# Own-token and output projections from unsplit fp32 weights, on alternating halves of TensorE's array

### What does this kernel compute?

```python
def hybrid_mixer(h, w_in, idx_k_g, idx_k_b, attn_norm_g, lower_bound, hgrn_norm_g, w_out):
    proj = jnp.einsum('btd,de->bte', h, w_in)
    aq, ak, av, ag, iq, ik, iw, hq, hf, hi, hg = split_columns(proj)
    o_attn = sparse_attention(aq, ak, av, iq, ik, iw, idx_k_g, idx_k_b)
    o_attn = rms_norm(o_attn, attn_norm_g) * jax.nn.silu(ag)
    o_hgrn = rms_norm(hgrn2(hq, hf, hi, lower_bound), hgrn_norm_g).reshape(B, T, HGRN_WIDTH)
    o_hgrn = o_hgrn * jax.nn.silu(hg)
    mixed = jnp.concatenate([o_attn, o_hgrn], axis=-1)
    return jnp.einsum('bte,ed->btd', mixed, w_out)
```

### What does the change do?

For the groups in `OWN_ONLY` and `OUT` the weights are no longer split, 28 chunks in all: their matmul reads the loaded float32 weights, with a float32 stationary operand of 64 columns. Even contraction steps write rows 0 to 63 of the result, odd ones rows 64 to 127, which are added later as before. The own tokens of `hi` and `av` keep the split form. PE_PLAN and SP_PLAN are unchanged; from the other plans only the removed steps are taken out.

```diff
+UNSPLIT = OWN_ONLY + OUT
...
-        hT_own = sb("hT_own", [P, KC, 2 * OWN], F32R)
+        hT_pair = sb("hT_pair", [P, KC, 2 * OWN], F32R)
+        hT_own = sb("hT_own", [P, KC, OWN])
...
                 if kind == "hT":
                     k = step[1]
                     hhi.wait(dve, k)
+                    dve.tensor_scalar(hT_own[:, k, :], xT[:, k, OWN0:NT], gain_x[:, k:k + 1], None, ALU.mult).then_inc(s_own, 1)
+                    dve.wait_ge(s_own, keys(ON_DVE, "hT").index(k) + 1)
...
-                elif kind == "mix":
-                    half = step[1]
-                    tr.wait_freed(act, ("mixHT",) if half else ("mixAT",))
...
-                    act.activation(mixT[:, 4 * half:4 * half + 4, 0:OWN], mixed[:, half, :, :], ACT.Copy).then_inc(mixhi.sem, 1)
...
-                elif kind == "mixlow":
...
+                c = chunk_of(g, k)
                 if g in OUT:
                     if k in (0, KC // 2):
-                        mixlo.wait(pe, 1 if k == 0 else 0)
-                elif g in OWN_ONLY or i == OWNT:
-                    once("ownT", lambda: pe.wait_ge(s_ownT, 2))
+                        tr.wait_freed(pe, ("mixHT",) if k == 0 else ("mixAT",))
+                elif g in OWN_ONLY:
+                    once(("own", k), lambda: pe.wait_ge(s_own, keys(ON_DVE, "hT").index(k) + 1))
+                elif i == OWNT:
+                    once("pair", lambda: pe.wait_ge(s_pair, 2))
                 else:
                     once(("hhi", k), lambda: hhi.wait(pe, k))
-                c = chunk_of(g, k)
-                once(("whi", c), lambda: whi.wait(pe, c))
+                if g in UNSPLIT:
+                    once(("raw", c), lambda: pe.wait_ge(s_loaded[RAW_SLOT[c]], 16 * (RAW_TURN[c] + 1)))
+                else:
+                    once(("whi", c), lambda: whi.wait(pe, c))
...
+                b = bank(banks(u), u)
+                if g in UNSPLIT:
+                    a = mixed[:, row_chunk(g, k) // 4, row_chunk(g, k) % 4, :] if g in OUT else hT_own[:, k, :]
+                    side = SIDES[k % 2][1]
+                    ins = pe.matmul(b[side, :], a, raw(c)[:, w], start=k < 2, stop=k >= KC - 2)
+                    if last:
+                        ins.then_inc(banks(u).sem, 1)
+                    return ins, c
...
-                    a = (mixT if g in OUT else hT_own)[:, row_chunk(g, k), :]
+                    a = hT_pair[:, k, :]
                     pe.matmul(b, a, m_hi, start=first, stop=False)
                     w_low()
                     ins = pe.matmul(b, a, m_lo, start=False, stop=last)
```

More of the change, by code:

```diff
@@ L123 @@
 ACT_PLAN = """
[L124 to L133, removed]
@@ L134 @@
-probT 3, high o0 2, high o0 1, attn, out ag, high o1 2, qT ag, mix 0, high o1 3, low 0, low 1, final 0, final 1
+hT 0, high hi 0, high hi 1, high hi 2, hT 1, hT 2, high ikw 0, hT 3, hT 4, high hi 3, norm 4, high hi 4, hT 5
+norm 3, hT 6, hT 7, norm 0, norm 1, R 0, out hi 1, norm 2, out hi 4, high hf 2, high hf 0, out hi 0, out hi 3
+R 1, high hf 1, out iq, high hf 3, out hi 2, ikT, floor, qT iq, kiT, high ak 1, index 0, index 1, high ak 0
+spread 0, index 2, index 3, summed, spread 1, high ak 2, spread 2, spread 3, out hq, qT hq, logs, kdT 0, kdT 1
@@ L135 @@
+kdT 2, high ak 3, kdT 3, decays, high av 0, qexp, out ak 0 0, S, out ak 0 1, high av 1, out ak 1 0, out ak 1 1
+high av 2, kswap 0, out aq, out ak 2 0, out ak 2 1, hout, ksplit 0, qT aq, out ak 3 0, biases, out ak 3 1
+ksplit 1, high av 3, kswap 1, out av 0, ksplit 2, out av 1, ksplit 3, score 0, score 1, score 2, score 3, out hg
+qT hg, probT 0, probT_own, out av 2, probT 1, out av 4, probT 2, out av 3, probT 3, attn, out ag, qT ag, low 0
+low 1, final 0, final 1
 """
 DVE_PLAN = """
-lo hi 0, hT 0, hT 1, lo hi 1, lo hi 2, hT 2, hT 3, lo hi 3, hT 4, hT 5, lo hi 4, hT 6, hT 7, lo iq 2, lo ikw 0
@@ L138 @@
[L138 to L147, removed]
@@ L148 @@
-final 1
+lo hi 0, hT 0, hT 1, lo hi 1, lo hi 2, hT 2, hT 3, lo hi 3, hT 4, hT 5, lo hi 4, hT 6, hT 7, lo ikw 0, own hi
+floor, lo hf 1, lo hf 2, lo hf 0, rope iq, lo hf 3, ikmul, ikvar, qT iq, iktwo, mulf 0 1, kiT, floor2, index 0
+mulf 0 0, lo ak 0, mulf 1 0, gate 0, mulf 1 1, index 1, index 2, index 3, summed, mulf 2 0, find 0, gate 1
+take 0, mulf 2 1, find 1, take 1, find 2, mulf 3 0, take 2, mulf 3 1, gate 2, gate 3, qT hq, find 3, sums
+take 3, decays, lo ak 3, find 4, take 4, find 5, take 5, gated 0, gated 1, find 6, gated 2, take 6, find 7
@@ L149 @@
+gated 3, gated 4, take 7, piece 0, find 8, piece 1, piece 2, take 8, find 9, piece 3, gated 5, take 9, piece 4
+lo av 0, find 10, piece 5, take 10, find 11, piece 6, qinf, take 11, find 12, take 12, find 13, take 13, rope aq
+find 14, take 14, find 15, take 15, krope 0, ksplit 0, biases, krope 1, qT aq, ksplit 1, score 0, krope 2
+ksplit 2, krope 3, score 1, ksplit 3, score 2, score 3, hnorm, qT hg, mix 1, own av, attn, asum, qT ag, mix 0
+final 0, final 1
 """
 POOL_PLAN = """
-floor, lo iq 3, norm 4, ownT, norm 3, norm 0, norm 1, norm 2, ikrs, lo ak 1, lo ak 2, lo aq 1, lo av 1, kzero
@@ L152 @@
-rotations, krope 0, lo av 2, krope 1, hnorm, lo av 3, krope 2, krope 3, lo ag 0, asum, final 0, final 1
+floor, norm 4, ownT, norm 3, norm 0, norm 1, norm 2, ikrs, lo ak 1, lo ak 2, lo av 1, kzero, rotations, krope 0
+lo av 2, krope 1, hnorm, lo av 3, krope 2, krope 3, asum, final 0, final 1
 """
@@ L203, with slots_of @@
     LAST_USE[chunk_of(proj_step[1], proj_step[4])] = at
-def slots_of(count):
+def slots_of(count, chunks):
     held, slot, turn, former = [None] * count, {}, {}, {}
-    for c in CHUNKS:
+    for c in chunks:
         i = min(range(count), key=lambda j: (-1 if held[j] is None else LAST_USE[held[j]], j))
@@ L214, in slots_of @@
     return slot, turn, former
-RAW_SLOT, RAW_TURN, RAW_FORMER = slots_of(LOADED)
-HIGH_SLOT, HIGH_TURN, HIGH_FORMER = slots_of(SPLIT)
+RAW_SLOT, RAW_TURN, RAW_FORMER = slots_of(LOADED, CHUNKS)
+HIGH_SLOT, HIGH_TURN, HIGH_FORMER = slots_of(SPLIT, [c for c in CHUNKS if c[0] not in UNSPLIT])
 FIRST = [c for c in CHUNKS if len(CHUNK_KS[c[0]][c[1]]) == 1]
@@ L340, in hymba_layer @@
             S = sb("S", [P, GH, GK], where=r)
-        with ExitStack() as r:
-            mixT = sb("mixT", [P, KC, 2 * OWN], F32R, where=r)
         region1 = sb("region1", [P, 4 * D])
@@ L411, in hymba_layer @@
         hlo = signal("s_hlo", keys(ON_DVE, "hT"))
-        s_ownT, s_rot = sem("s_ownT"), sem("s_rot")
+        s_own, s_pair, s_rot = sem("s_own"), sem("s_pair"), sem("s_rot")
         copied = signal("s_copied", [s[1] for s in of(ON_ACT, "out") if s[1] in BY_TOKEN and s[2] == OWNT])
@@ L427, in hymba_layer @@
         s_gateH, s_gateA = sem("s_gateH"), sem("s_gateA")
-        mixhi = signal("s_mixhi", keys(ON_ACT, "mix"))
-        mixlo = signal("s_mixlo", keys(ON_DVE, "mixlow"))
         s_lowsum, s_bias, s_bias2 = sem("s_lowsum"), sem("s_bias"), sem("s_bias2")
@@ L606, in _ @@
                     own = slice(OWN0, NT)
-                    pool.tensor_copy(hT_own[:, :, 0:OWN], hT_hi[:, :, own]).then_inc(s_ownT, 1)
-                    pool.tensor_copy(hT_own[:, :, OWN:P], hT_lo[:, :, own]).then_inc(s_ownT, 1)
+                    pool.tensor_copy(hT_pair[:, :, 0:OWN], hT_hi[:, :, own]).then_inc(s_pair, 1)
+                    pool.tensor_copy(hT_pair[:, :, OWN:P], hT_lo[:, :, own]).then_inc(s_pair, 1)
                 elif kind == "rotations":
@@ L812, in _ @@
                     act.activation(k_hi[:, j, :], k_raw[:, j, :], ACT.Copy).then_inc(k_high.sem, 1)
-                elif kind == "mix":
-                    half = step[1]
-                    tr.wait_freed(act, ("mixHT",) if half else ("mixAT",))
-                    if not half:
-                        act.wait_ge(s_on, 1)
-                    mi.wait_full(act, ("hout",))
-                    act.activation(mixT[:, 4 * half:4 * half + 4, 0:OWN], mixed[:, half, :, :], ACT.Copy).then_inc(mixhi.sem, 1)
                 elif kind == "biases":
@@ L1195, in project @@
                 w = slice(kq * w, (kq + 1) * w)
+                b = bank(banks(u), u)
[6 more added lines that the diff above has]
+                    return ins, c
                 m_hi, m_lo = high_part(c)[:, w], low_part(c)[:, w]
-                b = bank(banks(u), u)
                 if g == "ikw":
```

### What did one profiled run look like?

How to read it: one execution, slowest core, us unless ns; L and a number is a source line. 1 busy time by engine, 2 the same in 40 slices (tenths; PEclk the granted TensorE clock), 3 DMA queues, 4 the chain that set the end, 5 groups by cost and what they waited for, 6 DMA issues and landing times.

```text
span 196.8 us, 2887 instructions; the slowest of 8 cores (194.1 to 196.8 us)
## 1 busy us (share of the span) xinstructions
PE 172.0 (87%) x1032; PEld 145.3 (74%) x1032; DVE 137.8 (70%) x238; ACT 105.9 (54%) x164; POOL 44.5 (23%) x46
## 2 busy tenths in 40 slices
PE   0079998999699999995999999999999999998940
PEld 0047776777499889984999898798887887797730
DVE  0064363252989999989999959998559769278861
ACT  2087485839852535485792413079414966784351
POOL 4004108000020500040050293912370004001020
PEclk9999999999999999997599999999999999999996
DMA  6799999597960420559130322234500755576002
GB/s 158 241 297 245 231 364 309 171 320 273 257 210 2 129 84 3 201 170 342 39 107 0 110 108 47 87 104 139 202 14 3 245 182 213 169 189 180 0 0 53
DMA packets 10877, 30.50 MB, mean 155 GB/s; under 512 B 2208, under 2 KB 2784, under 8 KB 10864
## 3 DMA queue, kind: packets, MB, share of 16 engines
q1 hardware_dynamic: 10736, 30.06, 49.6%
q10 hardware_dynamic: 128, 0.27, 0.8%
HBM read 29.79 MB, written 0.26 MB: 153 GB/s over the span
## 4 chain that ended last, share of the span: by engine, by line
PE 60%; DMA 14%; DVE 9%; issue 5%; SPq 5%; ACT 3%; POOL 1%; POOLq 0%; DVEq 0%; ACTq 0%
PE psum L1164 12%; PE psum L1167 11%; PE psum L1170 11%; DMA x_t<-tokens 8%; DMA w_raw<-w_chunks 6%; PE psum L1212 6%; PE psum L1214 6%; SPq L528 5%; PE psum L1160 4%; DVE w_lo L513 3%; PE psum L1304 2%; PE psum L1290 2%; PE psum L1341 2%; PE psum L1259 2%; DVE small L920 1%
## 5 line engine op out<-in xcount | busy, mean ns | idle before, releaser
L513 DVE TENSOR_TENSOR w_lo<-w_raw,w_hi 128x1024 fp32r<-128x1024 f32 (+2 forms) x38 | 46.0, 1229 | 26.6 <-ACT w_hi L683 26.6
L683 ACT ACTIVATE w_hi<-w_raw 128x1024 fp32r<-128x1024 f32 (+2 forms) x46 | 46.1, 1026 | 17.3 <-DMA w_raw<-w_chunks 8.3
L1164 PE MATMUL psum<-hT_hi,w_hi 128*128 128x264 f32 (+1 forms) x136 | 41.0, 301 | 0.5 <-DVE f L901 0.5
L1170 PE MATMUL psum<-hT_hi,w_lo 128*128 128x264 f32 (+1 forms) x136 | 39.9, 293 | 0.6 <-DVE w_lo L513 0.6
L1167 PE MATMUL psum<-hT_lo,w_hi 128*128 128x264 f32 (+1 forms) x136 | 39.9, 293 | 0.0
L513 POOL TENSOR_TENSOR w_lo<-w_raw,w_hi 128x1024 fp32r<-128x1024 f32 x8 | 21.1, 2639 | 82.3 <-ACT w_hi L683 82.3
L1164 PE MATMUL psum<-w_hi,hT_hi 128*128 128x512 f32 (+1 forms) x64 | 26.6, 416 | 10.9 <-ACT w_hi L683 10.9
L1164 PEld LDWEIGHTS psum<-hT_hi,w_hi 128*128 128x128 f32 (+1 forms) x136 | 25.7, 189 | 2.8 <-DVE f L901 0.7
L1167 PEld LDWEIGHTS psum<-hT_lo,w_hi 128*128 128x128 f32 (+1 forms) x136 | 25.6, 189 | 1.6
L1170 PEld LDWEIGHTS psum<-hT_hi,w_lo 128*128 128x128 f32 (+1 forms) x136 | 25.5, 188 | 1.5 <-DVE w_lo L513 0.8
L1167 PE MATMUL psum<-w_lo,hT_hi 128*128 128x512 f32 (+1 forms) x64 | 26.3, 410 | 0.0
(11 more groups left out here) (187 smaller groups left out, 264.4 us busy)
## 6 DMA issues: line engine op xcount, KB each, us to landing
w_raw<-w_chunks SPq DMA_DIRECT2D x43, 512.0 KB, 5.5
xT<-tokens_t SPq DMA_DIRECT2D x8, 264.0 KB, 9.1
x_t<-tokens SPq DMA_DIRECT2D x3, 512.0 KB, 15.5
w_raw<-w_first SPq DMA_DIRECT2D x2, 256.0 KB, 5.1
x_t<-tokens SPq DMA_DIRECT2D x2, 256.0 KB, 11.7
x_t<-tokens SPq DMA_DIRECT2D x1, 320.0 KB, 15.2
w_raw<-w_ik SPq DMA_DIRECT2D x1, 288.0 KB, 8.6
kcos<-t_kcos SPq DMA_DIRECT2D x1, 264.0 KB, 6.4
```

Of the source, the lines that this page charges most:

```text
L513: return eng.tensor_tensor(low_part(c), raw(c), high_part(c).bitcast(F32), ALU.subtract)
L683: act.activation(high_part(c), raw(c), ACT.Copy).then_inc(whi.sem, 1)
L1164: pe.matmul(dst, a_hi, m_hi, start=first, stop=False)
L1170: return pe.matmul(dst, a_lo, m_hi, start=False, stop=last)
```

### How long did it take before?

| what | value |
|---|---|
| median of 3 runs | 199.28 us (198.97 to 204.25) |
| span of the profiled execution, slowest core | 196.8 us |
| TensorE matmuls busy | 172.0 us (87%) |
| VectorE busy | 137.8 us (70%) |
| ScalarE busy | 105.9 us (54%) |
| GpSimd busy | 44.5 us (23%) |
| `w_hi` of 128 x 1024, ScalarE | 43 times, 1053 ns each |
| `w_lo` of 128 x 1024, VectorE | 35 times, 1274 ns each |
| `w_lo` of 128 x 1024, GpSimd | 8 times, 2639 ns each |
| chain that ended last, by engine | PE 60%, DMA 14%, DVE 9%, issue 5% |

### What happened to the run time?

The edit cost 6.9% of the run time.

The changed kernel took 212.43 us (median of 4 runs, 212.14 to 213.51) against 199.31 us before (median of 4 on the same chip): a ratio of 1.0695, with a 95% interval of 1.063 to 1.0761. It is slower by 13 us. The ratios of this document compare fast executions alone; the slow one of 204.25 us before is in the median and not in the ratio. The profiled execution took 212.5 us; its spans lie between 206.6 and 210.5 us by core.

A forecast was written before the change was run, and what follows sets the result against it. The prediction took TensorE to set the time from 100 us on. It summed 199.3 + 12.8 (lone steps) + 3.5 (runs) - 5.6 (idle time and clock regained) = 210 us, range 202 to 222; without overlap 221.

The forecast's parts named there:

- TensorE is the bottleneck, and relieved engines will not help it.: From 100 us on TensorE sets the time, busy for all of 120 to 140 us; removed splits mostly burden engines with slack.
- A lone step costs 0.58 us more.: 22 of 56 changed steps, alone between full-width matmuls: 0.89 + 0.15 - 0.46 = 0.58 us more each, 12.8 us.
- In a run of neighbours the halves work side by side, at a price of 3.5 us for the seven runs.: Other 34 steps, in seven runs: about 0.5 us per run if halves overlap, 3.5 us in all; otherwise 14.6 us.
- Earlier weights and a freer VectorE give 5 to 6 us back.: TensorE's idle time at 45 to 60 and 80 to 100 us, plus clock loss: 5 to 6 us may return.
- What the change adds falls on TensorE,: Split steps of 0.46 us become float32 matmuls on TensorE, estimated at 0.89 us; idle only 1.75 and 2.58 us in two stretches.
- The way to no loss, a lone narrow step that overlaps its full-width neighbours,: Lone step costs no more than the pair's 0.46 us and idle time returns: 195 to 199 us; within 2%: 0.10.

### Why was the prediction right, and where a step of it was wrong?

The main cause of the 13 us: 22 of the 56 changed contraction steps stand alone between full-width matmuls of a TensorE that was already the bottleneck, and a lone float32 step on half the array costs it 1.20 us where the two matmuls of the split form cost 0.46. That is 22 x 0.74 = 16.3 us, of which a part came back. With every step of iq, hq, aq, hg and ag moved beside a partner on the other half the kernel took 202.34 us in place of 212.43; with the same order and both partners on the same half it took 212.42.

*TensorE is the bottleneck, and relieved engines will not help it.* This held. The page's busy time of VectorE fell from 137.8 to 109.3 us and that of ScalarE from 105.9 to 77.8, and the time rose.

*A lone step costs 0.58 us more.* The mechanism was right and the size too small: 0.74. The two instructions take 0.86 us (0.89 was estimated), and the change of the array's shape 0.34 in all, not 0.15; with the stationary operand padded to 128 columns, so that the shape stays, 1.10 us pass from neighbour to neighbour against 1.44. Of the surplus 0.40 us are float32 passes and 0.34 the shape. For the passes the Trainium skill, "FP8 and Floating Point Precision", section "Matmul Precision" (TensorE Precision Notes), says that true FP32 takes four passes through the array; the trace agrees, with 0.86 us for 512 columns, near four times the 0.23 us of one fp32r matmul. For the shape the Trainium skill, "TensorEngine Tiling (Array Packing)", section "Tiling Modes", says that a change of the tiling mode drains TensorE and that different tiles can load and multiply in parallel; the trace fits the first with the 0.34 us, and shows the second with the pair that takes 1.45 us from neighbour to neighbour where one step takes 1.44.

*In a run of neighbours the halves work side by side, at a price of 3.5 us for the seven runs.* Side by side was right, the price too high: it supposed that the first and the last half pass run without company. Two whole steps overlap. From the starts in both traces the seven runs cost 0.8 us more than before (the seven steps of iq 0.32, three of hg 0.67, two of hg 0.27, those of ag 0.24 and 0.02; two output steps 0.11 less, the last fourteen 0.6 less, their waits included).

*Earlier weights and a freer VectorE give 5 to 6 us back.* This is the step that failed, in its cause. The steps' surplus is 16.3 + 0.8 = 17.1 us, and the median core lost 13.6, so 3.5 us came back on balance. But with all the weight splits put back on the other engines and TensorE waiting for them the kernel took 212.09 us, no longer than the 212.43 without them. Most of what came back lies between three places in TensorE's order: the transposes of `ikT` (the index keys, near 53 us before), those of `kdT` (the keys of the recurrence, near 91 us) and the first matmul of `hout` (its output, near 121 us). Before `kdT` TensorE used to wait for the work of VectorE and ScalarE, and its longer steps now fill a part of that: its last wait there was 1.77 us on core 0 and is 0.56, in the changed kernel and with the splits put back alike. From `ikT` to `kdT` 8 lone steps should cost 5.9 us and cost 3.7; from there to `hout` 8 more cost 3.9. In the second stretch the clock has a part: before, it fell on every core near 90 us, after TensorE had waited, and on none does so there in the changed kernel. Busy time by stage of one core, first before and then after:

```profile
88.00:96.00 8.00, 6.03 (x36) 5.25 (x36) 7.71 (x24) 5.31 (x9) 0.00 (x0) 0.79 0.40 127
```

```profile
88.00:96.00 8.00, 7.64 (x49) 5.67 (x48) 6.72 (x14) 4.05 (x6) 2.40 (x1) 1.00 0.76 217
```

A mean of 0.79 over 8 us is 3.4 us at half of full speed, 1.2 in place of 2.4 GHz, and so at most 1.7 us of TensorE's time. How much of the 2.0 us between 5.9 and 3.9 this was is not shown; in the run with the splits put back the clock fell in the same way on two cores, and there the stretch from `kdT` to `hout` took 0.9 and 1.1 us longer than on the others.

*What the change adds falls on TensorE,* which stood idle only from 45 to 60 and from 80 to 100 us. This left out a term; before, TensorE also stood idle for 0.68 us from 30 to 45 us on the slowest core. VectorE now also makes the float32 copy of the own tokens, eight times 0.25 us, each ahead of a low part of the tokens for which GpSimd and then TensorE wait. From the last high part of the tokens to the first matmul that needs this operand of GpSimd 3.2 us pass, in place of 2.2. On the three cores on which TensorE waited longest there, 1.94 to 2.02 us, the clock then fell to half for 3.41 us, and the way from that matmul to `ikT` took 24.7 us instead of 23.2. So 2.5 us were lost ahead of `ikT` where the steps of iq account for 1.1; and behind it, where their surplus is 16.0, 11.1 were lost and 4.9 came back. This is near the forecast 5 to 6, but not by the engines that were freed.

The terms' errors offset each other: 12.8 + 3.5 - 5.6 were forecast, 16.3 + 0.8 - 3.5 happened on the median core. That 210 us came so near to 212.43 is in part luck.

*The way to no loss, a lone narrow step that overlaps its full-width neighbours,* did not occur: a lone step costs 1.20 us and not 0.46, and it starts later after its forerunner than a full-width matmul would, 0.21 us against 0.12.

### What carries over to other kernels?

In this kernel a matmul that uses half of TensorE's columns was cheap only where its partner for the other half stood in the same unbroken run of narrow steps: alone one cost 1.20 us, two on opposite halves 1.21 together. So a change of the operand's form and the order of the steps belong together, and keeping the order can turn a nearly even trade (1.1% slower with the steps in pairs) into a loss (7.0%). Work taken off engines with slack is worth what the engine at the limit waits for them in that stage, and if that engine's own steps grow too, they may fill the wait first. Price a step from the start of its forerunner to the start of the second matmul behind it, since both edges of a change of shape fall on the neighbours.

### What did the runs show that was not expected?

Two neighbouring steps overlap as wholes, though each is two instructions issued one after the other: four instructions in 1.01 us, two in 1.00. In a run of eight steps they do so even when two on one half are followed by two on the other, 3.64 us against 3.58 with the halves in turn, while a pair on one half that stood alone took 2.30 us from neighbour to neighbour against 1.45. And ScalarE and VectorE can do 28 and 32 us more work (105.4 and 141.7 us in place of 77.8 and 109.3), with TensorE waiting on each result, at no cost in time that these runs can show (212.09 against 212.43 us).
